# From the mixer's output projection on: plain float32 weight blocks held in TensorE, transposed activations moving past them, and a ring of 21 raw weight slots

## The chip, the cores and the metric

The kernel runs on the eight NeuronCores of one Trainium2 chip. Each core holds its own share of the activations and reads all weights; nothing is exchanged between the cores. The metric is the device time of the slowest core in microseconds (us), and the median of several runs stands for a kernel. Engines: TensorE (PE: matmul; PEld: its weight load), VectorE (DVE), ScalarE (ACT), GpSimd (POOL), SyncE (SP, which only issues DMA here).

## The reference

One inference step through two trunk layers, for 512 prompt tokens and 8 sample tokens (model width 1024, feed-forward width 2816). Every layer is feed-forward, token mixer, feed-forward, so there are six sub-layers, numbered n = 0 to 5; n = 1 is an attention and retention mixer (EVEN), n = 4 a gated short convolution (ODD).

```python
def _swiglu(h, w_in, w_out):
    a, b = jnp.split(h @ w_in, 2, axis=-1)
    return (jax.nn.silu(a) * b) @ w_out
...
        sh, sc, g = mods[:, :, 0], mods[:, :, 1], mods[:, :, 2]
        f = _swiglu(x * (1.0 + sc) + sh, w_ffn_in[l, 0], w_ffn_out[l, 0])
        x = _layernorm(DEEPNORM_ALPHA * x + 0.5 * g * f, ln_g[l, 0], ln_b[l, 0])
...
            y, nbuf = _odd_mixer(h, w_in_odd[o], conv_w[o], w_out_odd[o], buf)
        x = _layernorm(DEEPNORM_ALPHA * x + g * y, ln_g[l, 1], ln_b[l, 1])
```

`mods` come from a conditioning vector and the large matrix `w_ada`. All inputs and weights are float32.

## The kernel before, in words

**Rows.** The input part of n = 1 needs keys and values of all 512 tokens, so sub-layer 0 and the input projections of sub-layer 1 are computed for 512 rows on every core. From the output projection of sub-layer 1 on, a core works on its own 68 rows only (64 tokens, 2 of halo, 2 samples; `ROWS`). This last part is called the tail here.

**Weights.** All weights but `w_ada` lie in DRAM as 166 chunks of 128 x 2048 float32 (1 MB), used strictly in order (`STREAM`). Chunks 0 to 46 belong to the 512-row part; `FREE_FROM` = 47 is the first of the tail, which has 119: 4 for the output projection of n = 1, 33 for each feed-forward sub-layer (22 in, 11 out), 16 for n = 4 (12 in, 4 out). SP loads a chunk into a raw slot (4 slots, 9 from chunk 51 on) once its former chunk has been cut.

**The cut.** Each chunk is split into two reduced-precision parts of type fp32r: ScalarE rounds it to `w_hi`, then VectorE (1280 of the 2048 columns) and GpSimd (768, `POOL_PART`) subtract to get `w_lo` (`cut_until`, lines 1091, 1321, 629). Activations are split likewise (`h_hi`, `h_lo`), and a product is three matmuls: hi*hi, hi*lo, lo*hi (`parts`, line 692).

**The tail's shapes.** The activations (128 x 68) are the operand that TensorE holds; 512 weight columns move past. A chunk takes 12 such matmuls. The result has tokens on partitions and features on columns, so it must be transposed before the next product: `turn_row` (line 1025), `turn_hidden` (line 1039), `turn_mixed` (line 1063).

**Between two sub-layers** VectorE's `norm(n)` weights the result with the gate, adds the scaled residual, takes mean and variance with bn_stats, and makes the next input `h_row`; TensorE transposes it, ScalarE and VectorE split it. The gate, scale and shift vectors are read back from DRAM per sub-layer (`load_norm`, `load_next`) and joined with the norm's weights in `prepare`.

Of the kernel before, what the change touches and what calls it, by code (L numbers as in the profile page):

```python
# [18 lines left out]
NCORES = 8  # L19
# [32 lines left out]
POOL_PART = 768  # L52
# [6 lines left out]
HIDDEN_EVENTS = ("gated", "g_hi", "g_lo", "silu")  # L59
# [25 lines left out]
BIG = AT["in", EVEN, 4, 0]  # L85
FREE_FROM = AT["out", EVEN, 0, 0]
WIDE_FROM = AT["in", 2, 0, 0]


def ring_slots():  # L90

    raw, cut, last_raw, last_cut, plan = 0, 0, {}, {}, []
    for c in range(NW):
        nraw, ncut = (RAW_RING, 2) if c < WIDE_FROM else (RAW_RING + 5, 3)
        if c == WIDE_FROM:

            order = sorted(range(nraw), key=lambda s: (last_raw.get(s, NW) > FREE_FROM + 1, last_raw.get(s, -1)))
            cuts = sorted(range(ncut), key=lambda s: last_cut.get(s, -1))
        if c < WIDE_FROM:
            r, h = c % nraw, c % ncut  # L100
        else:
            r, h = order[(c - WIDE_FROM) % nraw], cuts[(c - WIDE_FROM) % ncut]
        plan.append((r, h, last_raw.get(r), last_cut.get(h)))
        last_raw[r], last_cut[h] = c, c
    return plan


RING = ring_slots()


def lead(c):

    return 1 if c + 1 < WIDE_FROM else 2

# [19 lines left out]
def const_layout():  # L134
    at = 0
    for name, width in (("ident", 128), ("sel_0", 128), ("sel_p", 128), ("bias_to", 32), ("ones", 128), ("strict", 128), ("slot_row", SLOTS * 128), ("slot_first", SLOTS * 128),
                        ("to_slot", SLOTS * ROWS), ("own_head", NH), ("tail", TT * NH), ("only_first", 1), ("prompt_row", 1),
                        ("lane", 1), ("page_of", NPG), ("gdec", 4), ("halo_live", 1), ("slot_col", SLOTS * ROWS),
                        ("neg_head", NH * ROWS), ("eps_ln", 1), ("eps_gn", 1)):
        CONST[name] = (at, at + width)  # L140
        at += width
    return at
# [6 lines left out]
def core_tables(core):  # L149
# [41 lines left out]
    neg = np.zeros((128, NH, ROWS))  # L191
    for h in range(NH):
        neg[h, h, :] = -1
    put("neg_head", neg)
# [43 lines left out]
def lay_ada(w_ada):  # L238
# [7 lines left out]
OUTPUTS = {"y": (ROWS, D), "k": (ROWS, MIX), "v": (ROWS, MIX), "logf": (NH, ROWS), "ret_prompt": (128, 4 * HD),  # L246
           "ret_slots": (128, SLOTS * 4 * HD), "u": (ROWS, D), "conv_old": (128, KT * SLOTS * 2)}


def build_step(nc, a, out):  # L250
# [7 lines left out]
    with ExitStack() as ctx:  # L258
# [12 lines left out]
        def row_of(at, sizes):  # L271
# [20 lines left out]
            "page_ids": ([128, SLOTS * NPG], I32), "page_f": ([128, SLOTS, NPG],), "page_sel": ([128, SLOTS],), "page_rows": ([128, SLOTS], I32)})  # L292
        region(end - top[0])
        (logf, fg_raw, fg_hi, fg_lo, b_fg, stats, moments, rstd, centre, q_slot, conv_old, conv_w, page_ids, page_f, page_sel, page_rows) = small.values()

        raw_at = [R_RAW + s * KB8 for s in range(RAW_RING)] + [R_ADA, R_ADA + KB8, R_G, R_G + KB8, R_ADA + 2 * KB8]
        raw = [put(f"raw{s}", [128, CHUNK], at) for s, at in enumerate(raw_at)]
        w_hi = [put(f"w_hi{s}", [128, CHUNK], at, F32R) for s, at in enumerate((R_HI, R_HI + KB8, R_G + 2 * KB8))]
        w_lo = [put(f"w_lo{s}", [128, CHUNK], at, F32R) for s, at in enumerate((R_LO, R_LO + KB8, R_G + 3 * KB8))]
# [33 lines left out]
        for u, part in enumerate((  # L333
# [10 lines left out]
        probs, probs_t, ret = (probs0, probs1), (probs_t0, probs_t1), (ret0, ret1)  # L344
        centred, squares, o_ret = probs0, probs1, probs1
# [21 lines left out]
        h_hi, h_lo = (put(t, [128, KT, ROWS], R_HTS + u * 4 * KT * ROWS, F32R) for u, t in enumerate(("h_hi", "h_lo")))  # L367
        m_sh, m_sc, m_gate, m_lng, m_lnb = row_of(R_H, {t: ([128, D],) for t in ("m_sh", "m_sc", "m_gate", "m_lng", "m_lnb")})[0].values()
        hid_hi, hid_lo = row_of(R_H + 20480, {t: ([128, FT, ROWS], F32R) for t in ("hid_hi", "hid_lo")})[0].values()
        h_row, y_weighted = row_of(R_X + 4096, {t: ([ROWS, D],) for t in ("h_row", "y_weighted")})[0].values()  # L370
        silu_a, gated = row_of(R_TMP, {t: ([ROWS, 2, GW],) for t in ("silu_a", "gated")})[0].values()
        cu, b_rows = row_of(R_GATE, {"cu": ([ROWS, D],), "b_rows": ([ROWS, 2, 512],)})[0].values()
        c_sb, up, z, z_tap, mixed = row_of(R_TMP, {
            "c_sb": ([ROWS, 512],), "up": ([128, KT, UP],), "z": ([128, 4, UP - HALO],), "z_tap": ([128, 4, UP - HALO],),
            "mixed": ([128, 4, ROWS],)})[0].values()
# [33 lines left out]
        def late(name, n, k):  # L409

            if name == "mods_in":
                return ev(name), 16 * 8 * (n - EVEN) + k
            if name == "hid_turned":
                return ev(name), FG * (FFN.index(n) - 1) + k
            if n in FFN and name in HIDDEN_EVENTS:
                return ev(name), (FG * (FFN.index(n) + 1) if n else 0) + k
            return ev(name), (2 * TT * n if n <= EVEN else 4 * TT + 2 * (n - EVEN - 1)) + k

        raw_full = [ev(f"raw_full{s}") for s in range(len(raw))]
        ada_full = [ev(f"ada_full{s}") for s in range(ADA_RING)]  # L420
        row_stored = [ev(f"row_stored{u}") for u in range(4)]
        raw_uses = {}
        raw_count = []
        for r, *_ in RING:
            raw_uses[r] = raw_uses.get(r, 0) + 1
            raw_count.append(raw_uses[r])
# [30 lines left out]
        def _(sp):  # L457
            next_w, slots_open = [0], [RAW_RING]

            def w_refill(c):  # L460

                while next_w[0] < NW:
                    k = next_w[0]
                    slot, _, before, _ = RING[k]
                    if before is None and slot >= slots_open[0] or before is not None and before > c + lead(c):
                        return
                    if before is not None:
                        sp.wait_ge(ev("lo_dve"), before + 1)
                        sp.wait_ge(ev("lo_pool"), before + 1)
                    sp.dma_start(raw[slot][:, :], a["w_all"][k]).then_inc(raw_full[slot], 16)  # L470
                    next_w[0] += 1
# [61 lines left out]
            for r, (g0, g1) in enumerate(ROUNDS):  # L533
# [30 lines left out]
            w_refill(FREE_FROM)  # L564
# [1301 lines left out]
```

## Time and profile before

| what | value |
|---|---|
| median of three runs | 1218.61 us (1217.8 to 1269.97) |
| profiled execution, span of its slowest core (core 1) | 1218.0 us |
| spans of the other cores | 1199.6 to 1216.8 us |
| busy share of the span: PE, DVE, ACT, POOL | 88%, 60%, 35%, 43% |
| DMA | 277.00 MB, mean 227 GB/s |
| tail: first matmul of the output projection to the end | 756.08 us to 1218.0 us |

The profile gives the span from the first to the last instruction and no other time for that execution; it lies 0.6 us below the median. A busy share is an average over stages with different limits. "PEclk" is the TensorE clock that was granted, as a share of full speed: 1.00 is 2.4 GHz, 0.50 is 1.2 GHz. A float32 matmul appears as two weight loads and two matmuls in the records (line 927 stands 64 times for 32 calls); a matmul of fp32r operands, or a transpose, is one of each.

### The profile page before, as it was taken

To read this page: it belongs to the slowest core of one execution; us is meant where nothing else is said; L and a number is where in the kernel's file an instruction comes from. 1 tells how busy PE (TensorE), PEld (TensorE's weight loads), DVE (VectorE), ACT (ScalarE), POOL (GpSimd) and SP (SyncE) were. 2 spreads that over 40 slices of the span, in tenths; PEclk is the share of its full clock that TensorE was granted. 3 is DMA by queue.
4 is the path that set the end of the run, shared out by engine and by line. 5 is a ranking of instruction groups with operands and counts; after the bars stand their busy time and mean duration, and the time that the engine had idled before them with its cause. 6 is when DMAs were issued, how large, how long until landed. Compare 5 with 4: busy or idle time off the path is not lost.

```text
span 1218.0 us, 11987 instructions; the slowest of 8 cores (1199.6 to 1218.0 us)
## 1 busy us (share of the span) xinstructions
PE 1065.9 (88%) x4721; PEld 676.5 (56%) x4721; DVE 731.7 (60%) x744; ACT 430.5 (35%) x409; POOL 526.1 (43%) x200
## 2 busy tenths in 40 slices
PE   6598999999999999869987899598978897758995
PEld 1255667766678667657864476254535554435553
DVE  0544343544443544563414663979999879678775
ACT  1211111111121221232235312465656665336663
POOL 0222222222222123183237000489757996456994
PEclk9889999999999999979998657799989998878998
DMA  7879785278863775612236343599969997956970
GB/s 237 281 299 284 284 283 204 87 289 292 298 248 104 268 287 181 207 40 72 104 117 230 130 165 117 217 280 341 340 245 301 341 349 245 311 183 188 357 282 10
DMA packets 41321, 277.00 MB, mean 227 GB/s; under 512 B 5589, under 2 KB 5973, under 8 KB 10033
## 3 DMA queue, kind: packets, MB, share of 16 engines
q1 hardware_dynamic: 40625, 267.77, 63.6%
q0 software_dynamic: 640, 8.45, 1.8%
q8 instruction: 38, 0.62, 0.2%
q14 instruction: 18, 0.15, 0.0%
HBM read 274.76 MB, written 1.44 MB: 227 GB/s over the span
## 4 chain that ended last, share of the span: by engine, by line
PE 60%; DVE 19%; POOL 8%; DMA 6%; ACT 4%; issue 2%; SPq 1%; ACTq 0%; DVEq 0%
PE ps L692 47%; DVE w_lo L1321 8%; POOL w_lo L629 7%; PE ps L714 6%; ACT w_hi L1091 2%; DMA ada_w<-w_ada 2%; DMA m_sh<-mods 1%; DMA e_lnb<-ln_b 1%; PE ps L927 1%; DVE x L1692 1%; PE ps L738 1%; PE ps L951 1%; DMA const<-t_const 1%; DVE x L1718 1%; POOL h_rows L655 1%
## 5 line engine op out<-in xcount | busy, mean ns | idle before, releaser
L629 POOL TENSOR_TENSOR w_lo<-raw,w_hi 128x768 fp32r<-128x768 f32 x166 | 484.4, 2934 | 568.9 <-ACT w_hi L1091 568.9
L1321 DVE TENSOR_TENSOR w_lo<-raw,w_hi 128x1280 fp32r<-128x1280 f32 x166 | 346.0, 2098 | 322.3 <-ACT w_hi L1091 316.1
L1091 ACT ACTIVATE w_hi<-raw 128x2048 fp32r<-128x2048 f32 x166 | 316.9, 1912 | 358.9 <-PE ps L692 348.7
L692 PE MATMUL ps<-w_hi,h_hi 128*68 128x512 f32 (+1 forms) x416 | 171.6, 413 | 33.4 <-POOL w_lo L629 14.4
L692 PE MATMUL ps<-w_hi,h_lo 128*68 128x512 f32 (+1 forms) x416 | 169.0, 406 | 0.0
L692 PE MATMUL ps<-w_lo,h_hi 128*68 128x512 f32 (+1 forms) x416 | 168.4, 405 | 0.0
L692 PE MATMUL ps<-h_hi,w_hi 128*128 128x512 f32 x384 | 158.9, 414 | 1.4 <-DVE h_lo L1360 1.4
L692 PE MATMUL ps<-h_lo,w_hi 128*128 128x512 f32 x384 | 151.1, 393 | 0.0
L692 PE MATMUL ps<-h_hi,w_lo 128*128 128x512 f32 x384 | 151.0, 393 | 0.0
L692 PEld LDWEIGHTS ps<-h_hi,w_hi 128*128 128x128 f32 x384 | 72.9, 190 | 69.4 <-issue 54.5
L692 PEld LDWEIGHTS ps<-w_hi,h_hi 128*68 128x68 f32 (+1 forms) x416 | 64.6, 155 | 79.3 <-issue 31.3
L714 PE MATMUL ps<-ada_w,cond_act 128*32 128x512 f32 x576 | 81.9, 647 | 4.8 <-DMA ada_w<-w_ada 4.8
L692 PEld LDWEIGHTS ps<-w_lo,h_hi 128*68 128x68 f32 (+1 forms) x416 | 64.8, 156 | 35.7 <-issue 3.5
L692 PEld LDWEIGHTS ps<-h_lo,w_hi 128*128 128x128 f32 x384 | 72.9, 190 | 16.5
L692 PEld LDWEIGHTS ps<-w_hi,h_lo 128*68 128x68 f32 (+1 forms) x416 | 65.0, 156 | 29.4 <-issue 2.8
L692 PEld LDWEIGHTS ps<-h_hi,w_lo 128*128 128x128 f32 x384 | 73.1, 190 | 13.2
L692 PE MATMUL ps<-w_hi,g_hi 128*128 128x512 f32 x176 | 68.6, 390 | 0.2
L692 PE MATMUL ps<-w_lo,g_hi 128*128 128x512 f32 x176 | 68.5, 389 | 0.0
L692 PE MATMUL ps<-w_hi,g_lo 128*128 128x512 f32 x176 | 68.5, 389 | 0.0
L692 PE MATMUL ps<-w_hi,hid_hi 128*68 128x512 f32 x148 | 60.9, 412 | 8.5 <-POOL w_lo L629 5.8
L692 PE MATMUL ps<-w_hi,hid_lo 128*68 128x512 f32 x148 | 60.0, 406 | 0.0
L692 PE MATMUL ps<-w_lo,hid_hi 128*68 128x512 f32 x148 | 59.9, 404 | 0.0
(271 smaller groups left out, 1062.9 us busy)
## 6 DMA issues: line engine op xcount, KB each, us to landing
raw<-w_all SPq DMA_DIRECT2D x166, 1024.0 KB, 11.0
ada_w<-w_ada SPq DMA_DIRECT2D x72, 1024.0 KB, 8.2
x<-x_in SPq DMA_DIRECT2D x4, 512.0 KB, 9.1
m_lng<-ln_g SPq DMA_DIRECT2D x5, 272.0 KB
m_lnb<-ln_b SPq DMA_DIRECT2D x5, 272.0 KB
m_gate<-mods SPq DMA_DIRECT2D x5, 264.0 KB
decay<-t_decay SPq DMA_DIRECT2D x1, 1088.0 KB, 8.0
m_sc<-mods SPq DMA_DIRECT2D x4, 264.0 KB
```

Source lines behind the costliest of these rows:

```text
L629: pool.tensor_tensor(w_lo[cut][:, 0:POOL_PART], raw[slot][:, 0:POOL_PART], w_hi[cut][:, 0:POOL_PART].bitcast(F32), ALU.subtract).then_inc( ...
L655: pool.tensor_tensor(row, x[:, j, w], (e_scp if j else e_sc0)[:, w], ALU.mult).then_inc(ev("scaled"), 1)
L692: mm = pe.matmul(into, l, r, start=first and step == 0, stop=final and step == 2)
L714: mm = pe.matmul(into[32 * u:32 * u + 32, :], cond_act[:, i % 2 * 4 + u, :], ada_w[i % ADA_RING][:, u, :], start=i % 2 == 0 and (u > 0 or ...
L738: mm = pe.matmul(ps[:, 2 * (g % 2) + u, :], cst(sel), ada_sums[g % 2][:, :], start=True, stop=True)
L927: mm = pe.matmul(ps[:, 4 + h % 2, j * ROWS:(j + 1) * ROWS], kr_t[half_of(h), h // 2, j * 128:(j + 1) * 128], qr_t[half_of(h), h // 2, :], ...
L951: mm = pe.matmul(ps[0:ROWS, 6, columns], probs_t[h % 2][:, j, :], vf_tok[:, j, columns], start=j == 0, stop=j == TT - 1)
L1091: act.activation(w_hi[cut][:, :], raw[slot][:, :], ACT.Identity).then_inc(ev("hi_done"), 1)
L1321: dve.tensor_tensor(w_lo[cut][:, POOL_PART:], raw[slot][:, POOL_PART:], w_hi[cut][:, POOL_PART:].bitcast(F32), ALU.subtract).then_inc(ev(" ...
L1692: chain(dve.scalar_tensor_tensor(own_x[:, w], own_x[:, w], ALPHA, y_weighted[:, w], ALU.mult, ALU.add))
L1718: dve.tensor_tensor(own_x, own_x, own(m_lnb), ALU.add).then_inc(ev("mods_free" if n + 1 < NSUB else "y_made"), 1)
```

## The change

In the tail the cut and both splits of the activations are gone. The weight chunk is used as it was loaded: each of its sixteen 128 x 128 blocks is the held operand of one float32 matmul, and the transposed activations (128 features x 68 rows) move past it. Results come out transposed, features on partitions, and stay so to the end: the transposes of the tail are gone, the gate, scale and shift vectors are turned once into one value per partition (`vectors`) and spread over the rows by ScalarE, and the sums of the norm over features are matmuls with a block of ones (`column_sums`). The cut of chunks 0 to 46 stays, with VectorE doing all 2048 columns and GpSimd none. The norm's squares and its root are ScalarE's (`Square`, `Sqrt`). Raw chunks of the tail go to 21 slots, made of memory that the 512-row part has finished with; SP keeps at most 6 loads in flight.

```diff
+FREE_SLOTS = 21
+FLIGHT = 6
...
             def own_product(n, g, q, bank):
-                w = weights(AT["in", n, g, q])
-                into = ps[0:ROWS, bank, :]
...
-                        mm = parts(into, (h_hi[:, 4 * q + t, :], h_lo[:, 4 * q + t, :]), w(t * 512, 512), q == 0 and t == 0, q == 1 and t == 3)
+                w = chunk(AT["in", n, g, q])
+                if g == 0:
+                    pe.wait_ge(*stepped(n - 1, 4 + q + 1))
+                for t in range(4):
+                    for u in range(4):
+                        mm = pe.matmul(turned_bank(bank)[:, u, :], w(t * 512 + u * 128), h_t[:, 4 * q + t, :],
+                                       start=(q, t, u) == (0, 0, 0), stop=(q, t, u) == (1, 3, 3))
                 mm.then_inc(ev("w_used"), 1)
-            def out_product(n, g, left):
-                w = weights(AT["out", n, g, 0])
+            def out_product(n, g, right):
+                w = chunk(AT["out", n, g, 0])
                 final = g == (FG if n in FFN else 4) - 1
                 for half in range(2):
                     for t in range(2):
-                        mm = parts(ps[0:ROWS, 4 + half, :], [v[:, 2 * g + t, :] for v in left], w(t * D + half * 512, 512),
-                                   g == 0 and t == 0, final and t == 1)
+                        for u in range(4):
+                            mm = pe.matmul(turned_bank(4 + half)[:, u, :], w(t * D + half * 512 + u * 128), right[:, 2 * g + t, :],
+                                           start=(g, t, u) == (0, 0, 0), stop=final and (t, u) == (1, 3))
...
+            def column_sums(tile, bank, ready):
+                for half in range(2):
+                    pe.wait_ge(*ready[half])
+                    for t in range(4):
+                        mm = pe.matmul(ps[:, bank, 0:ROWS], cst("ones"), tile[:, 4 * half + t, :],
+                                       start=(half, t) == (0, 0), stop=(half, t) == (1, 3))
+                mm.then_inc(ev("norm_sums"), 1)
+            def norm_sums(n):
+                column_sums(z_t, 6, (stepped(n, 1), stepped(n, 2)))
+                column_sums(t_t, 7, (rooted(n, 1), rooted(n, 2)))
...
-                    dve.tensor_tensor(w_lo[cut][:, POOL_PART:], raw[slot][:, POOL_PART:], w_hi[cut][:, POOL_PART:].bitcast(F32),
-                                      ALU.subtract).then_inc(ev("lo_dve"), 1)
+                    dve.tensor_tensor(w_lo[c % 2][:, :], raw[raw_slot(c)][:, :], w_hi[c % 2][:, :].bitcast(F32), ALU.subtract
+                                      ).then_inc(ev("lo_dve"), 1)
...
+                for half, t in enumerate(halves):
+                    dve.wait_ge(*((ev("w_used"), last + 1) if half else (ev("half_out"), n)))
+                    chain(dve.tensor_tensor(t_t[:, t, :], turned_bank(4 + half), gate_t[:, t, :], ALU.mult))
+                    if n == EVEN:
+                        dve.wait_ge(ev("x_turned"), half + 1)
+                    dve.scalar_tensor_tensor(z_t[:, t, :], turned_bank(2 + half) if n == EVEN else x_t[:, t, :], ALPHA, t_t[:, t, :],
+                                             ALU.mult, ALU.add).then_inc(ev("norm_vector_steps"), 1)
+                dve.wait_ge(*summed(n, 1))
+                for half, t in enumerate(halves):
+                    dve.scalar_tensor_tensor(z_t[:, t, :], by_column(ps[:, 6, :]), -1.0 / D, z_t[:, t, :], ALU.mult, ALU.add).then_inc(ev("norm_vector_steps"), 1)
...
+                dve.wait_ge(*rooted(n, 3))
+                chain(dve.reciprocal(deviation[:, :], deviation[:, :]))
+                if n + 1 < NSUB:
+                    for t in halves:
+                        chain(dve.tensor_tensor(h_t[:, t, :], h_t[:, t, :], by_column(deviation), ALU.mult))
+                        dve.tensor_tensor(h_t[:, t, :], h_t[:, t, :], shift_t[:, t, :], ALU.add).then_inc(ev("norm_vector_steps"), 1)
```

TensorE, the end of the output projection of n = 4, the step to n = 5 and the first chunk of its input. `mix_t`, `hid_hi` and `hid_lo` are the mixer's result, `raw_..` and `w_..` weight slots. Before:

```order
L692 MATMUL ps<-w_lo_80,hid_hi 68x512
L692 MATMUL ps<-w_hi_77,hid_hi 68x512
L692 MATMUL ps<-w_hi_77,hid_lo 68x512
L692 MATMUL ps<-w_lo_80,hid_hi 68x512
L1025 MATMUL ps<-const,h_row 128x68 [waits h_row]
L1025 MATMUL ps<-const,h_row 128x68 x3
L1002 MATMUL ps<-w_hi_76,h_hi 68x512 [waits h_hi,lo_pool,lo_dve]
L1002 MATMUL ps<-w_lo_79,h_hi 68x512
```

The same place in the changed kernel:

```order
L994 MATMUL ps<-mix_t,raw_71 128x68 [waits raw_full0,mix_made]
L994 MATMUL ps<-mix_t,raw_71 128x68 x15
L1005 MATMUL ps<-z_t,const 128x68 [waits norm_vector_steps]
L1005 MATMUL ps<-z_t,const 128x68 x3
L1005 MATMUL ps<-t_t,const 128x68 [waits norm_scalar_steps]
L1005 MATMUL ps<-t_t,const 128x68 x3
L983 MATMUL ps<-h_t,raw_72 128x68 [waits norm_vector_steps,raw_full1]
L983 MATMUL ps<-h_t,raw_72 128x68 x15
```

A chunk is now 16 calls with 68 moving columns in the place of 12 with 512; the waits for the cut (`lo_dve`, `lo_pool`) are gone, the wait for the chunk's load (`raw_full`) is TensorE's own; and sixteen sums with the block of ones stand between two sub-layers in the place of eight transposes.

SP, from the stores of the attention part to the first refills. Before:

```order
L572 DMA out_logf<-logf 8x68
L574 DMA out_ret_slots<-new_state 128x512 [waits state_made]
L470 DMA raw_70<-w_all 128x2048 [waits scored]
L511 DMA m_sc<-mods 66x1024
L512 DMA m_sc<-mods 2x1024
L511 DMA m_sh<-mods 66x1024
L512 DMA m_sh<-mods 2x1024
L592 DMA out_ret_prompt<-ret_state 128x256 [waits ret_state_made]
```

Now:

```order
L577 DMA out_logf<-logf 8x68
L457 DMA raw_75<-w_all 128x2048 [waits raw_full3,w_used]
L457 DMA raw_76<-w_all 128x2048 [waits raw_full4]
L457 DMA raw_77<-w_all 128x2048 [waits raw_full5]
L457 DMA raw_78<-w_all 128x2048 [waits raw_full0]
L581 DMA out_ret_slots<-new_state 128x512 [waits state_made]
L457 DMA raw_79<-w_all 128x2048 [waits raw_full1,scored]
L457 DMA raw_80<-w_all 128x2048 [waits raw_full2]
L585 DMA out_ret_prompt<-ret_state 128x256 [waits ret_state_made]
```

Chunks of the tail are loaded during the attention part, and the reads of `mods` and of the norm's weights for each sub-layer are gone from SP's queue.

## Rows read from the trace of the kernel before

**Rows 1.** Cores: span and mean granted clock

```profile
core 1: 1218.0 us, clock 0.919
```

**Rows 2.** The page's chain that ended last, by engine and by line

```profile
PE 60%; DVE 19%; POOL 8%; DMA 6%; ACT 4%; issue 2%; SPq 1%; ACTq 0%; DVEq 0%
PE ps L692 47%; DVE w_lo L1321 8%; POOL w_lo L629 7%; PE ps L714 6%; ACT w_hi L1091 2%; DMA ada_w<-w_ada 2%; DMA m_sh<-mods 1%; DMA e_lnb<-ln_b 1%; PE ps L927 1%; DVE x L1692 1%; PE ps L738 1%; PE ps L951 1%; DMA const<-t_const 1%; DVE x L1718 1%; POOL h_rows L655 1%
```

**Rows 3.** Busy time of the engines by stage, clock, DMA share, GB/s

```profile
0.00:500.00 500.00, 467.15 (x2162) 306.48 (x2163) 211.50 (x251) 98.62 (x96) 108.83 (x40) 0.98 0.70 247
500.00:660.00 160.00, 134.24 (x557) 101.82 (x556) 76.07 (x99) 50.84 (x48) 70.69 (x35) 0.90 0.30 105
660.00:755.80 95.80, 88.94 (x464) 58.05 (x461) 56.30 (x91) 28.11 (x57) 10.75 (x9) 0.64 0.38 139
755.80:1218.00 462.20, 375.61 (x1542) 210.16 (x1542) 387.87 (x305) 252.90 (x208) 335.87 (x117) 0.92 0.79 267
```

**Rows 4.** The page's costliest groups: the cut and the tail's matmul

```profile
L629 POOL TENSOR_TENSOR w_lo<-raw,w_hi 128x768 fp32r<-128x768 f32 x166 | 484.4, 2934 | 568.9 <-ACT w_hi L1091 568.9
L1321 DVE TENSOR_TENSOR w_lo<-raw,w_hi 128x1280 fp32r<-128x1280 f32 x166 | 346.0, 2098 | 322.3 <-ACT w_hi L1091 316.1
L1091 ACT ACTIVATE w_hi<-raw 128x2048 fp32r<-128x2048 f32 x166 | 316.9, 1912 | 358.9 <-PE ps L692 348.7
L692 PE MATMUL ps<-w_hi,h_hi 128*68 128x512 f32 (+1 forms) x416 | 171.6, 413 | 33.4 <-POOL w_lo L629 14.4
```

**Rows 5.** The same columns as rows 3, an undisturbed stretch of the tail

```profile
970.00:1000.00 30.00, 29.18 (x123) 16.04 (x122) 23.24 (x16) 20.07 (x14) 30.00 (x11) 1.00 0.99 338
```

**Rows 6.** Timeline, float32 matmuls at clock 0.50: start us, length us

```profile
694.13 1.48 PE L927 MATMUL ps<-qr_t,kr_t 64*128 64x68 f32 x6
694.03 1.40 PEld L927 LDWEIGHTS ps<-qr_t,kr_t 64*128 64x128 f32 x6
741.09 1.70 PE L968 MATMUL ps<-vr_tok,kr_tok 128*128 128x128 f32 x7
741.31 1.40 PEld L968 LDWEIGHTS ps<-vr_tok,kr_tok 128*128 128x128 f32 x6
```

**Rows 7.** Timeline, float32 matmuls at clock 1.00

```profile
680.53 0.33 PE L897 MATMUL ps<-lf_total,const 128*128 128x64 f32 x2
680.71 0.39 PE L898 MATMUL ps<-logf_tok,const 128*128 128x64 f32 x2
680.93 0.39 PE L897 MATMUL ps<-lf_total,const 128*128 128x64 f32 x2
```

**Rows 8.** Columns of rows 3, the attention part in 10 us steps

```profile
700.00:710.00 10.00, 10.00 (x58) 7.69 (x58) 8.74 (x10) 1.21 (x3) 0.97 (x1) 0.50 0.56 210
730.00:740.00 10.00, 9.51 (x64) 8.60 (x63) 2.58 (x6) 1.82 (x5) 0.00 (x0) 0.50 0.31 113
740.00:750.00 10.00, 10.00 (x69) 7.34 (x68) 4.58 (x11) 2.97 (x5) 0.00 (x0) 0.75 0.04 13
```

**Rows 9.** Columns of rows 3, around the norm before n = 4

```profile
1008.60:1016.60 8.00, 2.25 (x11) 1.19 (x9) 7.54 (x12) 2.42 (x4) 3.69 (x2) 0.88 0.83 315
1016.60:1024.00 7.40, 7.06 (x25) 4.25 (x26) 7.28 (x11) 3.92 (x4) 2.71 (x1) 0.67 0.54 178
1024.00:1034.00 10.00, 9.34 (x40) 4.96 (x39) 10.00 (x5) 6.48 (x5) 8.62 (x4) 1.00 0.63 197
```

**Rows 10.** Groups of 128 x 272 elements; durations of one cut on VectorE

```profile
L1712 DVE TENSOR_TENSOR h_lo<-ps,h_hi 128x272 fp32r<-128x272 f32 x6 | 2.3, 428 | 0.0
L1253 ACT ACTIVATE h_hi<-ps 128x272 fp32r<-128x272 f32 x6 | 2.4, 398 | 9.5 <-PE ps L1025 9.5
L1321 DVE TENSOR_TENSOR w_lo<-raw,w_hi x166: 1476/2092/3158, 58.4 to 1198.5; 128x1280 fp32r<-128x1280 f32 x166
```

**Rows 11.** Timeline: a transpose after a norm, the last store

```profile
1015.50 0.72 PE L1025 MATMUL ps<-const,h_row 68*128 68x68 f32 x4 [5.36 <-DVE h_row L1706]
1212.71 0.29 SPq L616 DMA_DIRECT2D out_y<-x  x1
```

More of the change, by code:

```diff
@@ L58 @@
 ODD_GROUPS = ("c0", "u0", "b0", "c1", "u1", "b1")
[L59 removed]
+HIDDEN_EVENTS = ("gated", "silu")
 ADA_RING = 3
@@ L84, with raw_slot, before_in_slot @@
 NW = len(STREAM)
-BIG = AT["in", EVEN, 4, 0]
 FREE_FROM = AT["out", EVEN, 0, 0]
[L87 to L113, printed above, removed]
+FREE_SLOTS = 21
+FLIGHT = 6
+ROW_VECTORS = ((5, 5), (10, 5), (15, 3))
+LN_AT = 8 * 3 * sum(k for _, k in ROW_VECTORS)
+NVEC = LN_AT + 2 * NSUB * KT
+def raw_slot(c):
+    k = (c - FREE_FROM) % FREE_SLOTS
+    return c % RAW_RING if c < FREE_FROM else (FREE_FROM + k) % RAW_RING if k < RAW_RING else k
+def before_in_slot(c):
+    return c - RAW_RING if c < FREE_FROM + RAW_RING else c - FREE_SLOTS
 def column_positions(core):
@@ L1258, in _, with spread @@
-            root(TT, ROWS)
-            high_row(EVEN + 1)
+                act.activation(cat_t[:, 4 * half:4 * half + 4, :], turned_bank(half), ACT.Identity).then_inc(ev("cat_copied"), 1)
+            def spread(n):
+                act.wait_ge(ev("vectors_joined"), n)
+                for tile, v in ((gate_t, gate3), (scale_t, scale3), (shift_t, shift3))[:3 if n + 1 < NSUB else 1]:
+                    act.activation(tile[:, :, 0:PR], v[:, 0, :].unsqueeze(2).to_broadcast([128, KT, PR]), ACT.Identity)
+                    act.activation(tile[:, :, PR:ROWS], v[:, 1:3, :].rearrange("p c k -> p k c"), ACT.Identity).then_inc(ev("spread"), 1)
@@ L1306, in _ @@
-                root(TT + n - EVEN, ROWS)
-                if n + 1 < NSUB:
-                    high_row(n + 1)
+                        act.activation(silu_a[:, g % 2, :, :], turned_bank(g % 4)[:, 0:2, :], ACT.Silu).then_inc(ev("silu"), 1)
+                else:
+                    for half in range(2):
+                        act.wait_ge(ev("w_used"), AT["in", n, 3 * half, 1] + 1)
+                        if half:
+                            act.wait_ge(ev("cu_made"), 1)
+                        act.activation(c_sb[:, :, :], turned_bank(3 * half), ACT.Identity).then_inc(ev("c_gate_made"), 1)
@@ L1311, in _ @@
+                norm(n)
         @block.vector
@@ L1716, in norm @@
[L1716 to L1726 removed]
+                halves = [slice(0, 4), slice(4, 8)]
@@ L1778, in convolve @@
[L1778 to L1782 removed]
+                        dve.wait_ge(ev("w_used"), AT["in", n, 3 * half + 2, 1] + 1)
+                        gate = turned_bank((2, 1)[half])
+                        chain(dve.tensor_tensor(mix_t[:, tiles, HALO:PR], z[:, :, 0:OWN], gate[:, :, HALO:PR], ALU.mult))
```

510 lines of the change are left out of this document (192 added, 318 removed).

## The prediction

> **What bounds the kernel now.** I read the cores first: the slowest spans 1218.0 us at a mean clock of 0.919 [rows 1], 0.6 us below the median of 1218.61, so a sum made against this execution is a sum against the median. The chain of waits gives TensorE 60% and puts 47% on line 692, but VectorE's and GpSimd's cut has another 15% of it [rows 2]: two kinds of stages are mixed. The stages separate them [rows 3]. Up to 500 us TensorE is busy 467 of 500 us and everything else is idle half the time or more; there the cut hides. In the tail (755.8 us on) TensorE, VectorE and GpSimd are each busy 336 to 388 of 462 us and DMA at 0.79: nothing alone is full, all are close. In an undisturbed stretch the DMA engines are at 0.99 with 338 GB/s [rows 5], which is 1.0486 MB / 338 GB/s = 3.10 us a chunk; TensorE's twelve matmuls take 12 x 0.23 = 2.8 us there and GpSimd 2.9 to 3.1 us [rows 4]. The tail's 119 chunks take 462 us, 3.9 us each with the norms.
>
> **Part by part: the 512-row stages.** GpSimd's share of the cut, 2934 ns on average, goes; VectorE's grows from 1280 to 2048 columns. Its shortest cut took 1476 ns [rows 10], times 1.6 is 2.36 us. Where the cut is waited for (the short groups before 660 us) the later of the two parts was GpSimd's 3.1 us, so about 0.8 us goes for each of three such waits: -2.4 us. At the start VectorE makes the last activation part behind its longer first cut: +0.9 us. Elsewhere TensorE, busy 93%, covers it. In the attention part, four small transposes, one copy and four 24-element operations come in: bounds 0 and +3 us; loads that now run there (17 chunks by its end) meet stretches with DMA shares of 0.31 and 0.04 [rows 8], bounds 0 and +3 us. Splitting the mixer's result is gone: -0.4 us. I take -1 us in all, bounds -6 and +6, so the tail starts at 755 us.
>
> **The tail's matmuls.** Each chunk is 16 float32 calls, 32 records of weight load and matmul; 119 x 32 = 3808. What one pair costs is the whole question. The nearest rows are L927: a float32 block of 128 columns held, 68 columns moving, the new shape but for 64 rows in the place of 128. Five intervals take 1.48 - 0.42 = 1.06 us, 0.212 us each, and the weight loads are 0.33 us long, (1.40 - 0.33)/5 = 0.214 us apart [rows 6]. L968, with all 128 rows and 128 moving columns, gives the same: (1.70 - 0.42)/6 = 0.213 and (1.40 - 0.33)/5 = 0.214 us. So neither the rows nor the moving columns set it: the 128 columns of weight load do, and the matmul hides behind them. Both ran at clock 0.50. At clock 1.00 L897 and L898 have a 128-column block and 64 moving columns: records start at 680.53, 680.71 and 680.93, two in 0.18 to 0.22 us, 0.11 us a pair at most [rows 7].
>
> The Trainium skill ("TensorE: Matmul & The Clock Gate", section "The mechanism" of part 3) says that a weight load overlaps with matmuls in flight only where they use other row groups. By that a pair would be load and matmul in series, 0.213 + 0.13 us (a 68-column transpose at half clock, [rows 11]), and 3808 pairs would take 1306 us in the place of 811; rows 6 speak against it, since L968 uses all 128 rows in load and matmul, and its pairs stand no further apart than its loads.
>
> **Which clock.** From 700 to 740 us TensorE was busy in 39.5 of 40 us, and the clock stood at 0.50 all through (two of the four steps are shown, the others have 10.00 of 10.00 at 0.50); it rose only in the step from 740 to 750 us [rows 8], while L968 streamed 128 columns behind every load. Elsewhere in the trace it rises while 512-column matmuls follow each other: after the norm it was 0.67 for 7 us with TensorE busy 7.06 of 7.40 us, then 1.00 [rows 9]. And it falls when TensorE idles in a norm: 2.25 of 8.00 us busy, clock 0.88, then half speed [rows 9]. The new stream is L927's: long loads, short matmuls. I find no stretch in the trace where such work raised the clock, and 40 us where it did not. The new norm still leaves TensorE waiting. So after the first norm I expect half speed to the end. The first four chunks start right behind long matmuls at clock 1.00; whether it holds through them is open: 4 x 32 x 0.11 = 14.1 us or x 0.213 = 27.3; I take 20.7. The other 115 chunks: 3680 x 0.213 = 783.8 us. Together 804.5 us.
>
> The Trainium skill (the same page, "Why this matters for your kernels") asks only that TensorE be kept busy continuously for full clock. By that rule the new tail, with few waits, would be at 1.00; the row of 700 to 710 us, busy 10.00 of 10.00 at 0.50, does not agree. Its result is the first rival.
>
> **The norms.** From the last output matmul to the next input matmul, at half clock, with VectorE's 128 x 272 operation at 0.43 us and ScalarE's at 0.40 [rows 10], and matmul ends 0.42 us after their start [rows 6]: end 0.4; gate and residual of the second half 1.0; eight of the column sums' records 8 x 0.213 and end 2.1; subtract the mean 0.5; square 0.5; sums of squares 16 x 0.213 and end 3.8; root, reciprocal, two operations on h 1.5. Sum 9.8, say 10 us, bounds 7 (sums overlap better) and 14 (a table load of ScalarE falls in it); four of them 40 us. They stand in the place of gaps such as the 8.00 us step of rows 9. The last one goes to the output: 8.5 us to the reciprocal, four operations 1.9, and from the last store's issue to the end 1218.0 - 1212.7 = 5.3 us [rows 11]: 16 us.
>
> **Hidden.** DMA needs 3.10 us a chunk [rows 5] against 6.8 of TensorE; SILU, gating and convolution have 13.6 us for two chunks. All they had on the path before is gone, but TensorE alone is longer than all of it. If TensorE were at full clock, 3.5 us a chunk, DMA would still be covered.
>
> **Sum.** 755 + 804.5 + 40 + 16 = 1615.5 us span, 1616 us with the 0.6. TensorE's tail alone, 805 us against 462 us for everything before.
>
> **Rivals.**
> 1. *The clock comes back after every norm, or holds.* For it: in the old tail it came back each time [rows 9], and the new stream never waits for a cut. Against: rows 8. Then 3808 x 0.11 = 419, four norms at 7.5 (the sums take half) = 30, end 13.5: 755 + 419 + 30 + 13.5 = 1217.5, with the 0.6 1218 us; 1200 to 1240 with some half-speed starts. Decided by whether short matmuls behind long loads count as the busy work that raises the clock.
> 2. *The weight load is not the bound.* The transposes of line 1025 have 128 held and 68 moving columns and stand (0.72 - 0.33)/3 = 0.13 us apart at half clock [rows 11]. If plain float32 blocks went like that at full clock, TensorE would need some 3808 x 0.065 = 248 us, DMA would be the bound: (119 - 17) x 3.10 = 316 us, and the whole 755 + 316 + 30 + 13.5 + about 10 for gaps = 1125 us. Against: L927 and L968 are no transposes, as the new calls are none, and show 0.213.
> 3. *Mixed:* some sub-layers at either clock, by where the waits fall: halfway, about 1400 us.
> 4. *The change doesn't do what it says:* its instruction order shows sixteen calls a chunk and no cut in the tail, so this has no chance worth naming.
>
> The forecast itself is the case on the slow side; rivals 1 and 2 are those that end not slower. Rival 1 decides at the clock, not at the work.
>
> **How the numbers follow.** Forecast 0.84, rival 1 0.10, rival 2 0.03, rival 3 0.03. The range holds the forecast's case alone, since less than 2 in 10 is outside: low end 1616 - 7 (first chunks at full clock) - 12 (norms at 7 us) - 6 (start) - some 10 for a stretch or two at full clock = 1581; high end 1616 + 7 + 16 + 6 + 19 (pairs at 0.218, for waits at chunk borders) = 1664. About 2% is what a measurement of this kernel can tell from no change: faster 0.04 (rival 2, an edge of rival 1), same 0.09, slower 0.87.
>
> **What would show it.** In the changed kernel's profile: the clock at 0.50 in the tail from the first norm on; pairs of load and matmul 0.213 us apart in lines 983 and 994, 6.8 us a chunk; DMA share in the tail near 0.45; TensorE above 90% of the chain; gaps of about 10 us with 32 records of line 1005 in them; the output projection of n = 1 starting within 6 us of 755. The prediction is wrong if the clock goes to 1.00 within a feed-forward sub-layer: then 1218 is the number. If pairs stand 0.34 us apart at half clock, the loads did not overlap and it is far above my range.

## The result, and the profile after

| | median us | runs | from to |
|---|---|---|---|
| before | 1219.59 | 4 | 1217.8 to 1269.97 |
| after | 1605.38 | 4 | 1604.19 to 1606.7 |

The changed kernel takes 1.3167 times as long as the one before, 95% interval 1.3147 to 1.3187. In some executions the cores of one die ran at a lower clock and took longer (the 1269.97 here, and the high ends above 1250 and the 1681.2 below): ratios and intervals leave them out, medians do not. The forecast was 1616 us, with a range of 1580 to 1664.

The profiled execution took 1606.7 us; its slowest core spans 1604.9 us. Beside [rows 1], the mean granted clock fell from 0.919 to 0.700 (0.700 to 0.704 on the eight).

```profile
core 3: 1604.9 us, clock 0.700
```

Where the clock is lost is seen in the stages; columns as in [rows 3], the same cuts, then the tail in pieces.

```profile
0.00:500.00 500.00, 466.36 (x2186) 310.15 (x2187) 231.49 (x251) 102.00 (x98) 6.13 (x7) 0.97 0.78 245
...
660.00:755.80 95.80, 88.03 (x477) 58.65 (x476) 54.37 (x92) 30.27 (x64) 7.83 (x8) 0.64 0.50 186
755.80:1604.90 849.10, 830.76 (x3951) 828.89 (x3950) 56.08 (x154) 30.20 (x76) 0.00 (x0) 0.51 0.39 133
...
753.00:768.00 15.00, 15.00 (x140) 14.87 (x138) 0.88 (x2) 2.37 (x8) 0.00 (x0) 1.00 1.00 332
768.00:775.00 7.00, 4.17 (x34) 3.74 (x33) 4.36 (x10) 1.09 (x3) 0.00 (x0) 0.87 1.01 344
775.00:800.00 25.00, 24.66 (x116) 24.69 (x116) 3.51 (x12) 3.60 (x8) 0.00 (x0) 0.50 1.00 349
...
970.00:1000.00 30.00, 30.00 (x142) 30.00 (x142) 0.88 (x2) 0.00 (x0) 0.00 (x0) 0.50 0.44 153
1100.00:1200.00 100.00, 100.00 (x470) 100.00 (x471) 1.48 (x5) 1.42 (x5) 0.00 (x0) 0.50 0.47 158
```

In TensorE's time and clock the first and third stage stand as in [rows 3], and so does the second between them (129 of 160 us busy, clock 0.89). GpSimd's share of the cut is gone from them, and in the third the transfers rose from 139 to 186 GB/s, since chunks of the tail are loaded there. The tail went from 462 to 849 us. There TensorE is busy 831 of 849 us, VectorE fell from 388 to 56 and GpSimd from 336 to nothing. The output projection of n = 1 runs at clock 1.00 (753 to 768 us); in the norm behind it TensorE is busy 4.17 of 7.00 us; then the clock is 0.50 and stays so, with TensorE busy 100.00 of 100.00 us from 1100 to 1200 us. The row of 970 to 1000 us stands beside [rows 5]: the DMA engines went from 0.99 and 338 GB/s to 0.44 and 153.

The page's costliest groups stand beside [rows 4]. The cut of GpSimd is gone, and VectorE's is 47 whole chunks.

```profile
L983 PE MATMUL ps<-h_t,raw 128*128 128x68 f32 x2496 | 533.4, 421 | 8.2 <-DVE h_t L1652 8.2
L983 PEld LDWEIGHTS ps<-h_t,raw 128*128 128x128 f32 x2496 | 532.8, 333 | 8.9 <-issue 8.9
L1260 DVE TENSOR_TENSOR w_lo<-raw,w_hi 128x2048 fp32r<-128x2048 f32 x47 | 107.7, 2291 | 242.1 <-ACT w_hi L1055 242.0
```

The chain of waits through the tail (start us, length us, what) is nearly all TensorE: three sub-layers like the first, and n = 4 in the middle.

```profile
753.66 14.51 PE ps L994 x128
...
775.34 150.42 PE ps L983 x704
925.76 75.09 PE ps L994 x352
1000.86 3.43 PE ps L1005 x16
...
1005.26 3.69 PE ps L1005 x16
...
1011.01 150.42 PE ps L983 x704
...
1591.81 3.43 PE ps L1005 x16
```

A pair of load and matmul takes 14.51 / 128 = 0.113 us at full clock and 150.42 / 704 = 0.2137 us at half, 6.84 us a chunk. From 1000.86 to 1011.01 is a norm: 10.15 us.

### The profile page after: what moved, and what is told of

Same layout as the page of the kernel before. It is cut to its first block, busy times and chain, and to the rows that moved or that the text cites. A ratio compares the mean times of both kernels' runs of the same rounds, so it can differ in the third digit from the quotient of the medians.

```text
span 1604.9 us, 16105 instructions; the slowest of 8 cores (1590.0 to 1604.9 us)
## 1 busy us (share of the span) xinstructions
PE 1514.6 (94%) x7159; PEld 1295.2 (81%) x7159; DVE 418.6 (26%) x594; ACT 206.6 (13%) x282; POOL 42.6 (3%) x34
## 4 chain that ended last, share of the span: by engine, by line
PE 88%; DVE 4%; DMA 4%; ACT 2%; SPq 1%; POOL 1%; issue 1%; DVEq 0%; ACTq 0%
PE ps L983 33%; PE ps L660 27%; PE ps L994 17%; PE ps L681 4%; PE ps L1005 2%; DMA ada_w<-w_ada 2%; DMA e_lnb<-ln_b 1%; DVE w_lo L1260 1%; PE ps L900 1%; ACT w_hi L1055 1%; PE ps L924 1%; POOL h_rows L631 1%; DMA const<-t_const 1%; PE ps L690 0%; PE ps L928 0%
## 5 line engine op out<-in xcount | busy, mean ns | idle before, releaser
L983 PE MATMUL ps<-h_t,raw 128*128 128x68 f32 x2496 | 533.4, 421 | 8.2 <-DVE h_t L1652 8.2
L983 PEld LDWEIGHTS ps<-h_t,raw 128*128 128x128 f32 x2496 | 532.8, 333 | 8.9 <-issue 8.9
L994 PE MATMUL ps<-hid,raw 128*128 128x68 f32 x1056 | 225.9, 421 | 0.0
L994 PEld LDWEIGHTS ps<-hid,raw 128*128 128x128 f32 x1056 | 225.6, 333 | 0.0
L1260 DVE TENSOR_TENSOR w_lo<-raw,w_hi 128x2048 fp32r<-128x2048 f32 x47 | 107.7, 2291 | 242.1 <-ACT w_hi L1055 242.0
L1055 ACT ACTIVATE w_hi<-raw 128x2048 fp32r<-128x2048 f32 x47 | 89.8, 1911 | 259.9 <-PE ps L660 259.9
L1670 DVE TENSOR_TENSOR hid<-silu_a,ps 128x136 f32<-128x136 f32 x33 | 9.8, 296 | 434.7 <-ACT silu_a L1241 434.7
L660 PE MATMUL ps<-w_hi,h_hi 128*128 128x512 f32 (+1 forms) x120 | 49.9, 416 | 9.6 <-DVE w_lo L1260 7.3
L660 PE MATMUL ps<-w_lo,h_hi 128*128 128x512 f32 (+1 forms) x120 | 49.1, 409 | 0.0
L660 PE MATMUL ps<-w_hi,h_lo 128*128 128x512 f32 (+1 forms) x120 | 48.9, 408 | 0.0
```

The lines of the kernel that those rows point to most:

```text
L660: mm = pe.matmul(into, l, r, start=first and step == 0, stop=final and step == 2)
L983: mm = pe.matmul(turned_bank(bank)[:, u, :], w(t * 512 + u * 128), h_t[:, 4 * q + t, :], start=(q, t, u) == (0, 0, 0), stop=(q, t, u) == ( ...
L994: mm = pe.matmul(turned_bank(4 + half)[:, u, :], w(t * D + half * 512 + u * 128), right[:, 2 * g + t, :], start=(g, t, u) == (0, 0, 0), st ...
L1055: act.activation(w_hi[c % 2][:, :], raw[slot][:, :], ACT.Identity).then_inc(ev("hi_done"), 1)
L1260: dve.tensor_tensor(w_lo[c % 2][:, :], raw[raw_slot(c)][:, :], w_hi[c % 2][:, :].bitcast(F32), ALU.subtract).then_inc(ev("lo_dve"), 1)
L1670: dve.tensor_tensor(hid[:, 2 * g:2 * g + 2, :], silu_a[:, g % 2, :, :], turned_bank(g % 4)[:, 2:4, :], ALU.mult).then_inc(ev("gated"), 1)
```

## The experiments

All but one (cut_vector) start from the changed kernel. Diffs are excerpts. **Theory A** is the prediction's: the pauses of the norm drop the clock, a stream of 128-column loads with 68-column products does not bring it back, and the load sets a pair's pace. **Theory B**: something else holds the clock down (how long the chip has run, eight cores together, a TensorE that is always busy). **Rival C**: the product, not the load, sets the pace.

**pad128: the input projections move 128 columns instead of 68.**

```diff
-mm = pe.matmul(turned_bank(bank)[:, u, :], w(t * 512 + u * 128), h_t[:, 4 * q + t, :],
+mm = pe.matmul(ps[:, bank, u * 128:(u + 1) * 128], w(t * 512 + u * 128), h_wide[:, 4 * q + t, :],
...
```

> The kernel after, but in the four input projections behind the first norm every product moves 128 activation columns instead of 68 (60 columns of padding whose results nobody reads; the raw ring has 20 slots for the room). The output projections stay at 68. Theory A (the granted clock falls in each norm and stays at 0.50 because a stream of 128-column weight loads with 68-column products doesn't lift it; the weight load sets the pair's pace): the padded products hide behind the load, so a pair costs nothing more, and the clock comes back within some us of each input projection: the 78 chunks of input projections take 3.55 us each instead of 6.82. If the 68-column stream holds the clock once it is up, the output projections go at full clock too: 753.7 + 14.5 + 7.4 for the start, 115 x 3.55 = 408, three norms of about 10, about 8 of half clock at the starts, 13 at the end: about 1235 us. If it doesn't hold it, the 37 chunks of output projections stay at 6.82: about 1355. Theory B (the clock is held down by something that the padding leaves as it is: the time the core has run, eight cores at once, a TensorE that is busy all the time): 1605 and clock 0.50. Theory C (the products, not the load, set the pair's pace): the input projections get longer, 78 x 32 pairs at up to 1.88 times 0.213 us, well over 1900.

Measured: 1230.88 us (1230.41 to 1233.01), 1.012 times the kernel before (1.0087 to 1.0153). Nearly twice the product columns in 78 of 119 chunks, and 374 us less than the changed kernel. Windows of its slowest core, columns as in [rows 3], around the first two norms:

```profile
772.00:775.00 3.00, 2.89 (x13) 2.92 (x14) 2.80 (x9) 0.00 (x0) 0.00 (x0) 0.50 1.00 339
775.00:778.00 3.00, 3.00 (x20) 3.00 (x19) 0.18 (x1) 2.76 (x7) 0.00 (x0) 0.62 1.01 363
778.00:781.00 3.00, 3.00 (x29) 3.00 (x28) 0.00 (x0) 0.55 (x1) 0.00 (x0) 1.00 1.01 347
...
852.00:892.00 40.00, 40.00 (x361) 40.00 (x359) 1.18 (x3) 0.28 (x1) 0.00 (x0) 1.00 0.85 302
...
900.00:903.00 3.00, 2.30 (x11) 2.33 (x12) 2.86 (x8) 0.00 (x0) 0.00 (x0) 0.50 0.00 0
```

The clock falls in the norm. The first input projection starts at 772.1 us at 0.50 and has 1.00 from 778 us on, so it is back some 5 us in; the second starts at 900.7 us at 0.50, and the window of 903 to 906 us (not shown) has 0.91, so there it took some 3 us. The row of 852 to 892 us is the output projection with its 68 columns: it holds the 1.00 that it was given. So B falls, and C with it: a pair with 128 moving columns costs no more than one with 68 (29 in 3.00 us beside 361 in 40.00, both at 1.00).

**filler and filler_one: long products in the norm's waits,** in four norms, or (with `n in (1,)`) in the first one alone.

```diff
+            def fill(n, count):
+                for _ in range(count if n in (1, 2, 3, 4) else 0):
+                    pe.matmul(ps[:, 1, :], ident, const[:, 0:512], start=True, stop=True)
             def norm_sums(n):
+                fill(n, 2)
                 column_sums(z_t, 6, (stepped(n, 1), stepped(n, 2)))
+                fill(n, 1)
                 column_sums(t_t, 7, (rooted(n, 1), rooted(n, 2)))
+                fill(n, 5)
```

> The kernel after, with 8 plain float32 products of 512 moving columns put into the waits of each of the norms after the mixer and of sublayers 2 to 4 (2 ahead of the first sums, 1 ahead of the second, 5 ahead of the next projection; their results are not used), some 0.4 us for each of their two records at full clock. Theory A (TensorE's pauses in the norm are what drops the clock, and the stream holds it if it never falls): granted clock 1.00 from the mixer's output projection to the end, pairs of 0.111 us, 119 chunks of 3.55 us = 422, norms of about 8, end 12: 753.7 + 422 + 32 + 12 = about 1220 us (1212 to 1235). Theory B (the clock falls whatever the norm does): about 1605, with the fall at another place. Between them, if the stream itself lets the clock fall after a while: 1300 to 1550, and the place of the fall tells it.

> The same products in the wait of the mixer's norm alone; the norms of sublayers 2 to 4 pause as in the kernel after. Theory A: clock 1.00 through sublayer 2 (33 chunks at 3.55 us instead of 6.82, 108 us less), then a fall in its norm and 0.50 to the end: about 1497 us. If one fall's absence is enough for the whole tail (the norm is not what drops it): about 1220. Theory B: about 1605.

Measured: filler 1234.73 us (1232.56 to 1261.82), ratio 1.0146 (1.0103 to 1.019), at the upper end of what was expected; filler_one 1503.22 us, one run. The window of filler_one's filled norm, columns as in [rows 3], and its chain:

```profile
768.00:781.00 13.00, 12.92 (x71) 8.74 (x69) 7.99 (x20) 1.10 (x3) 0.00 (x0) 1.00 1.00 327
...
776.40 4.34 PE ps L1012 x10
780.74 78.56 PE ps L983 x704
859.30 39.32 PE ps L994 x352
...
907.46 150.43 PE ps L983 x704
```

The same 704 pairs take 78.56 us behind a filled norm (0.112 us each) and 150.43 behind an unfilled one. The sub-layer at full clock was unchanged work; only the pause ahead of it was different, and in the filled pause the clock stayed at 1.00. So it is each norm's pause that drops the clock, and each costs the sub-layer behind it. Whether short products in the pause would hold the clock as well was not tried. In filler the last products of each norm ran past the moment when `h_t` was ready: a norm took 10.85 us there and 7.71 in filler_short, below, which is 10 us faster.

**burst: 10 long products in the middle of sub-layer 2,** nothing in the norms.

```diff
+                            if (n, g, q) == (2, 4, 0):
+                                for _ in range(10):
+                                    pe.matmul(ps[:, 7, :], ident, const[:, 0:512], start=True, stop=True)
                             own_product(n, g, q, g % 4)
```

> The kernel after with one group of 10 plain float32 products of 512 moving columns in the middle of sublayer 2's input projection (ahead of its ninth chunk, clock 0.50 there, results unused), nothing in the norms. If work with long products lifts the clock and the 68-column stream then holds it until the next pause: the clock is 1.00 from about there to sublayer 2's norm, 25 chunks at 3.55 instead of 6.82 us are 82 us less, the group itself costs some 12: about 1535 us; the norm then drops it again. If the stream of 68-column products pulls the clock down again by itself: about 1610 to 1617.

Measured: 1532.61 us, one run, 73 us less than the changed kernel. The chain:

```profile
773.09 54.86 PE ps L983 x256
827.94 11.06 PE ps L1027 x20
839.00 49.98 PE ps L983 x448
888.98 39.32 PE ps L994 x352
...
936.91 150.43 PE ps L983 x704
```

The same line takes 0.214 us a pair ahead of the burst and 0.112 behind it, and 800 pairs keep that pace until the norm. 800 x 0.102 - 11.06 = 70.5 us accounts for nearly all of the gain. This is the cleanest sight of both halves: the stream with 68 columns holds the clock that it has, and did not raise it.

**moving34: half of the activation columns** (the other rows are left out of the computation).

```diff
-mm = pe.matmul(turned_bank(bank)[:, u, :], w(t * 512 + u * 128), h_t[:, 4 * q + t, :],
+mm = pe.matmul(turned_bank(bank)[:, u, 0:34], w(t * 512 + u * 128), h_t[:, 4 * q + t, 0:34],
...
-mm = pe.matmul(turned_bank(4 + half)[:, u, :], w(t * D + half * 512 + u * 128), right[:, 2 * g + t, :],
+mm = pe.matmul(turned_bank(4 + half)[:, u, 0:34], w(t * D + half * 512 + u * 128), right[:, 2 * g + t, 0:34],
```

> The kernel after with 34 of the 68 activation columns in every product of the tail (half of the rows are left out of the computation, the weights are all loaded). Theory A (at either clock the 128-column weight load sets the pair's pace, the product is hidden): no change, 1605 us, a pair still 0.213 us at half clock. Rival C (the product's columns count in the pace): up to 811 us of pairs shrinks, to half of it (1200) if the product alone set it, 1480 or so if it shared it with the load.

Measured: 1617.04 us in the execution that was profiled (two runs, 1617.04 and 1681.2). Half the product columns saved nothing; it is 12 us slower. The slowest core's windows, columns as in [rows 3]:

```profile
745.00:750.00 5.00, 4.37 (x23) 1.57 (x22) 2.77 (x5) 0.58 (x2) 0.00 (x0) 1.00 0.77 252
750.00:755.00 5.00, 5.00 (x39) 4.87 (x37) 0.00 (x0) 2.13 (x7) 0.00 (x0) 0.79 1.00 346
755.00:760.00 5.00, 5.00 (x25) 5.00 (x25) 0.00 (x0) 0.00 (x0) 0.00 (x0) 0.50 0.96 315
```

A pair is where it was, 5.00 / 25 = 0.20 us by this count and 471 of them in 100 us in mid-tail. C falls again. What no theory had foreseen is the fall itself: the stream starts at 750.3 us at clock 1.00, TensorE is busy 5.00 of 5.00 us, and the clock goes down with no pause in the stream; all eight cores show it. With 68 columns, behind waits of the same length (4.37 of 5.00 us busy in both), the 128 pairs stayed at 1.00. The first chunks took 24.9 us in the place of 14.5 and the norm behind them, at half clock, 10.2 in the place of 7.2; this core's tail started 3.4 us earlier. That makes up the 10 us between the two spans.

**held64: 64 of each block's 128 columns as held weights** (half of the tail's output columns is left out).

```diff
-return lambda at: raw[raw_slot(c)][:, at:at + 128]
+return lambda at: raw[raw_slot(c)][:, at:at + 64]
...
```

> The kernel after with 64 of each block's 128 columns as the held weights (half of the output columns of the tail is left out of the computation; the transfers and the number of products stay, each product still moves 68 activation columns). Theory A (the weight load sets the pace): half the load, so a pair at half clock falls from 0.213 us to what the product itself takes, at least half of it, 0.107 to 0.12 us; 32 pairs then take 3.4 to 3.9 us a chunk at half clock, 1.7 to 2.0 at full, against 3.10 us for its transfer: 753.7 + 119 x 3.1 to 3.9 + some 50 for norms and end = 1175 to 1270 us. Rival (each pair has a price of its own that the load's columns don't set): the pair stays near 0.213 us at half clock and the time at 1605.

Measured: 1104.78 us, one run, below the range I gave. Windows of its slowest core:

```profile
767.00:770.00 3.00, 1.45 (x13) 1.48 (x14) 2.86 (x8) 0.00 (x0) 0.00 (x0) 0.50 1.00 328
770.00:773.00 3.00, 3.00 (x30) 3.00 (x29) 1.49 (x7) 1.34 (x5) 0.00 (x0) 0.50 0.98 333
773.00:776.00 3.00, 3.00 (x51) 3.00 (x51) 0.29 (x1) 2.25 (x5) 0.00 (x0) 0.96 0.98 311
...
775.00:790.00 15.00, 15.00 (x258) 15.00 (x256) 1.18 (x4) 1.19 (x5) 0.00 (x0) 1.00 0.99 340
...
850.00:950.00 100.00, 72.19 (x1048) 68.84 (x1046) 10.72 (x29) 6.44 (x16) 0.00 (x0) 0.95 1.00 339
```

258 pairs in 15 us are 0.058 us each at full clock, about half of the 0.112 of a full load. The 128-column load sets the pace, as A has it; whether the 0.058 us are the shorter load's or already the product's own is not shown. I had put the time too high. The clock fell in the norm, but some 5 us behind it it was up again, though each product moves 68 columns as before; beside a load of half the length the same product no longer leaves the clock at 0.50. Then the chunks went at the transfers' 339 GB/s, with TensorE waiting 28 of 100 us and the clock at 0.95 all the same. And I had added all 119 transfers and the norms: from 753.7 us on, about where the tail starts, to the end are 349 us with the norms in them, less than 119 x 3.10 = 369 alone, so some chunks had landed ahead of the tail and the transfers went on during the norms.

**cut_vector: the kernel before, with VectorE alone making the low parts up to chunk 46** and GpSimd's share kept from chunk 47 on: the piece of the change that shortens waits in the first 660 us.

```diff
+                    if c < FREE_FROM:
+                        next_cut[0] += 1
+                        continue
...
+                    at = 0 if c < FREE_FROM else POOL_PART
-                    dve.tensor_tensor(w_lo[cut][:, POOL_PART:], raw[slot][:, POOL_PART:], w_hi[cut][:, POOL_PART:].bitcast(F32),
+                    dve.tensor_tensor(w_lo[cut][:, at:], raw[slot][:, at:], w_hi[cut][:, at:].bitcast(F32),
```

> The kernel before with one piece of the change alone: up to chunk 46 VectorE makes the whole low part of each weight chunk and GpSimd none (the share of 768 columns on GpSimd stays from chunk 47 on). By the prediction's step for the front: the tail starts about 2.4 us earlier, nothing else moves: 1216 to 1218 us, a difference that only the narrow interval can show. Rival: the GpSimd share was not what the chain waited for, no change, or VectorE's longer 2.30 us cut delays its other work: 1219 to 1224.

Measured: 1208.04 us (1206.24 to 1257.32), ratio 0.9908 (0.9879 to 0.9936): some 11 us or 0.9% faster than the kernel before, a small gain but clear of its interval. The expectation, 1216 to 1218 us, was missed: the gain is more than four times the 2.4 us that the prediction gave the piece. The chain on core 1, first of the kernel before:

```profile
554.72 1.93 ACT w_hi L1091
...
559.93 67.18 PE ps L692 x288
...
639.65 3.12 POOL w_lo L629
642.90 4.37 PE ps L692 x12
...
652.72 10.08 PE ps L692 x36
663.27 2.07 ACT kr_t L1178 x4
```

and of cut_vector:

```profile
552.02 1.93 ACT w_hi L1096
...
556.38 65.59 PE ps L696 x288
...
632.20 2.30 DVE w_lo L1327
634.54 3.03 PE ps L696 x12
...
642.06 8.48 PE ps L696 x36
651.01 2.07 ACT kr_t L1183 x4
```

From the first row to the last it is 108.6 us before and 99.0 with the piece; the changed kernel has 99.1. The waits for GpSimd's 3.12 us give way to 2.30, as the prediction had it. But the groups of twelve matmuls behind them shrink too, from 4.37 to 3.03 us, and the 36 from 10.08 to 8.48: the longer wait had dropped the clock there as well, and that part was the larger one. The windows around the second group of twelve on core 1, before and in cut_vector, show it (columns as in [rows 3]):

```profile
643.00:648.00 5.00, 5.00 (x16) 2.82 (x17) 1.81 (x4) 0.64 (x1) 2.79 (x1) 0.70 0.49 193
...
634.50:638.00 3.50, 3.46 (x15) 2.13 (x16) 2.68 (x3) 0.35 (x1) 0.00 (x0) 1.00 0.68 248
```

**filler_short and filler_attn: is there a faster version?** The first fills each of four norms with 4 long products instead of 8. The second adds to it 5 ahead of the attention part's first scores and 2 of 272 columns in each head. The diff stands against filler, then against filler_short.

```diff
-                fill(n, 2)
+                fill(n, 1)
...
-                fill(n, 5)
+                fill(n, 2)
...
+            for _ in range(5):
+                pe.matmul(ps[:, 1, :], ident, const[:, 0:512], start=True, stop=True)
...
+                for _ in range(2):
+                    pe.matmul(ps[:, 4 + h % 2, 0:4 * ROWS], ident, const[:, 0:4 * ROWS], start=True, stop=True)
```

> As the kernel with products in all four norms' waits, but with 4 in each instead of 8 (1, 1 and 2): just as long as the waits. If that is enough to hold the clock: 3 to 4 us less in each of four norms, 1218 to 1222 us, level with the kernel before. If it is not, the clock falls in some norm: 1300 to 1605.

> The same, and in the attention part (clock 0.50 from about 685 to 740 us in the kernel after) 5 products of 512 columns in the pause ahead of the first head's scores and 2 of 272 columns in each head. If long products hold the clock there too, TensorE's stretch of 55 us at half clock shortens by what VectorE doesn't limit, 8 to 20 us after some 6 us of the products' own: 1203 to 1215 us, faster than the kernel before. If VectorE is the bound there or the clock doesn't hold: 1222 to 1235.

Measured: filler_short 1224.08 us (1221.12 to 1329.92), ratio 1.0042 (1.0024 to 1.006), 2 us above what was expected; filler_attn 1229.05 us (1223.67 to 1230.45), ratio 1.0085 (1.0055 to 1.0115), not the gain that theory A expected, but within the range named for no gain. In the attention part of filler_attn (slowest core) the clock is up for a while, then between the two levels:

```profile
680.00:690.00 10.00, 10.00 (x53) 5.59 (x52) 7.42 (x14) 4.46 (x8) 0.00 (x0) 0.93 1.00 403
690.00:700.00 10.00, 10.00 (x55) 7.24 (x55) 9.19 (x10) 1.21 (x3) 0.00 (x0) 0.73 0.07 26
700.00:710.00 10.00, 10.00 (x50) 7.30 (x50) 7.54 (x10) 1.61 (x4) 0.97 (x1) 0.61 0.55 210
```

VectorE is busy 7.4 to 9.2 of 10 us there. The likely account, not taken apart by a run, is that the extra products took what the clock gave and that VectorE limits the rest. Of the seven variants that compute the whole result (moving34 and held64 leave part of it out), cut_vector is the fastest; no complete version of the changed tail beat the kernel before.

## Why the prediction was right, and where its terms were off

The case forecast is the one that came. The sum against the chain of the changed kernel:

| step | forecast us | measured us |
|---|---|---|
| start of the tail | 755 | 753.7 |
| first 4 chunks | 20.7 (14.1 to 27.3) | 14.5 |
| 115 chunks at half clock | 783.8 | 3 x 150.42 + 3 x 75.09 + 82.16 + 27.31 = 786.0 |
| four norms | 40 (28 to 56) | 7.2 + 10.2 + 10.15 + 10.15 = 37.7 |
| end | 16 | 13.1 |
| span | 1615.5 | 1604.9 |

**The pair.** Forecast 0.213 us, measured 0.2137, from [rows 6], where 64 rows or 128 moving columns made no difference. pad128 and moving34 showed it in the tail itself for 128, 68 and 34 moving columns, held64 for the load. Where the prediction's fallback lay, 0.34 us for loads that do not overlap, nothing was seen. The Trainium skill ("TensorE: Matmul & The Clock Gate", part 3, "The mechanism") says that a weight load overlaps matmuls in flight only where the row groups differ. Taken by itself, that line does not describe these pairs: they use all 128 rows in both, and stand 0.2137 us apart.

**The clock.** The forecast was a fall in the first norm and 0.50 to the end, and the windows show just that. Its reasons were shown one at a time: filler_one the norm, burst and pad128 that longer products lift it, all three that the 68-column stream holds it. The Trainium skill (the same page, "Why this matters for your kernels") has the rule behind the first rival: keep TensorE continuously busy and it runs at full clock. That is not what this chip did: 100.00 of 100.00 us busy at 0.50 in the changed kernel, and in moving34 a fall with TensorE busy all the time. The first rival's price was sound, though. With the norms filled the tail took the clock it assumes, and the time was 1224 us where it said 1218. What in the stream keeps the clock down stays open in part: 68 moving columns did not raise it behind loads of 128 columns and did behind loads of 64 (held64).

**First chunks.** I split the difference between holding and falling at once, 20.7 us. They held: 14.5. This is the largest error among the rows of the table, 6.2 us. moving34 shows that the other end was real for a slightly different stream.

**Norms and end.** Both were 2 to 3 us short of the forecast. In the first norm the sums still ran at full clock (7.2 us in all, near the lower bound of 7); the others at 10.2 were as worked out. The end has 1591.81 to 1604.9 = 13.1 us.

**The start.** -1 us was forecast and the tail of the slowest core starts 2.4 us earlier than in the kernel before (753.7 and 756.1). That it came so close is luck. The two are different cores, and on core 1 alone the tail starts at 756.1 us before, at 748.6 in the changed kernel and at 743.4 in cut_vector: -7.5 us, outside the bounds of 6. Two terms were mis-sized and in part cancelled. The cut with VectorE alone was put at -2.4 us; on core 1 it was worth 99.0 - 108.6 = -9.6, since the clock's share was left out. What the rest of the change adds in front of the tail is then 748.6 - 743.4 = 5.2 us, more than the 1.4 us that the sum gave it. On core 1 from the row of kr_t to the slots' products it takes 85.3 us in the changed kernel, 83.1 before and 82.7 in cut_vector; the remainder lies ahead of 555 us, in the wait for a load of the norm's bias (the changed kernel gets there at 554.95, cut_vector at 552.02). Which of the added steps make up those 5 us was not tested, and single executions differ by more from core to core (in the changed kernel the tail starts between 738.7 and 753.7 us).

**The signs named in advance.** The DMA share was 0.47 in the window of 1100 to 1200 us (near 0.45 was named), 0.39 in the whole tail. TensorE has 97% of the chain in the tail (62.0, 31.1 and 3.7% on three lines), 88% of the whole.

## What to carry to other kernels

Price plain float32 blocks by their weight load and by the clock that the stream will be granted, not by the product's columns: the same 704 pairs were 78.6 or 150.4 us. If a stream of long loads and short products is planned, look at what precedes it: the one with 68 columns kept the clock that it found (the one with 34 did not), so a pause of a few microseconds at its head can double its time, and a few long products in that pause (or padding that hides behind the load) win the time back. And when a wait is shortened in any kernel, look at the group behind it as well, since its clock may come back too.

## What the runs showed of the hardware that I had not expected

- A stream of back-to-back pairs with 34 moving columns lost the full clock with TensorE busy 5.00 of 5.00 us; the one with 68 kept it for 800 pairs; the one with 128 brought it back within some 5 us (0.50, 0.62, 1.00 in three steps of 3 us). Held columns were 128 in all three.
- Fewer held columns are worth about their share: 0.058 us a pair with 64, 0.112 with 128, both at clock 1.00. With 64 held the stream with 68 moving columns also brought the clock back by itself (0.50, 0.50, 0.96 in three steps of 3 us behind the norm), which it did not do with 128.
- TensorE waiting for transfers in short pieces, 28 of 100 us in held64, kept a clock of 0.95.
- A wait shortened by 0.8 us was worth 2.1 where it kept the clock up: the twelve matmuls behind it took 3.03 us in the place of 4.37.
